# Neighbourhood attention of an encoder layer: weighing and the spread of reciprocals put into one run for each group of four items

**Profiler page.** One profiled execution on the slowest core, in us unless ns is written; L12 is line 12 of the kernel. 1 busy time (PEld: TensorE's weight loads), 2 busy tenths in 40 slices (PEclk: granted clock), 3 DMA queues, 4 the chain that ended last, 5 costly groups with the idle time before them and its releaser, 6 DMA issues.

```text
span 2085.4 us, 28974 instructions
## 1 busy us (share of the span) xinstructions
PE 2031.3 (97%) x9990; PEld 1623.2 (78%) x9990; DVE 1307.6 (63%) x1761; ACT 822.4 (39%) x1361; POOL 486.8 (23%) x339
## 2 busy tenths in 40 slices
PE   7999999999989999999999999999999999999996
PEld 6778887655667788788888888888888888887885
DVE  6799834888767855886665566556653543434546
ACT  6222212444467811363443344334433433424223
POOL 4112203666721134111122112211200100102101
PEclk9999999999999999999999999999999999999998
DMA  5151667411089241212211121211156544341103
GB/s 186 66 162 70 203 177 199 81 45 45 18 173 196 67 171 61 91 36 66 70 49 62 65 69 47 65 65 65 45 197 236 186 141 158 129 150 32 41 31 121
DMA packets 83264, 215.79 MB, mean 103 GB/s; under 512 B 26624, under 2 KB 27008, under 8 KB 83200
## 3 DMA queue, kind: packets, MB, share of 16 engines
q1 hardware_dynamic: 82336, 213.85, 33.4%
q10 hardware_dynamic: 864, 1.13, 0.1%
HBM read 156.75 MB, written 58.20 MB: 103 GB/s over the span
## 4 chain that ended last, share of the span: by engine, by line
PE 76%; DVE 9%; issue 7%; ACT 2%; POOL 2%; DMA 2%; SPq 1%; ACTq 0%; POOLq 0%; DVEq 0%
PE ps L326 22%; PE ps L328 22%; PE ps L327 22%; DVE qstd L748 2%; PE ps L1291 2%; POOL key_sum L1147 1%; DVE qt L761 1%; PE ps L1237 1%; DMA raw<-in_w 1%; PE ps L1325 1%; PE ps L1245 1%; DMA KLB<-qkl 1%; PE ps L1301 1%; DVE WL L322 1%; PE ps L1209 1%
## 5 line engine op out<-in xcount | busy, mean ns | idle before, releaser
L326 PE MATMUL ps<-NH,WH 128*128 128x512 f32 x840 | 334.3, 398 | 19.5 <-DVE WL L731 9.6
L327 PE MATMUL ps<-NL,WH 128*128 128x512 f32 x840 | 331.0, 394 | 0.0
L328 PE MATMUL ps<-NH,WL 128*128 128x512 f32 x840 | 330.9, 394 | 0.0
L2477 DVE TENSOR_TENSOR NL<-raw,NH 128x1024 fp32r<-128x1024 f32 x66 | 82.3, 1247 | 197.6 <-ACT NH L2330 197.6
L326 PE MATMUL ps<-NL,NH 128*128 128x512 f32 x528 | 205.9, 390 | 0.2
L326 PEld LDWEIGHTS ps<-NH,WH 128*128 128x128 f32 x840 | 160.2, 191 | 58.3 <-DVE NL L725 10.7
L327 PE MATMUL ps<-NH 128*128 128x512 f32 x528 | 205.5, 389 | 0.0
L328 PE MATMUL ps<-NL 128*128 128x512 f32 x528 | 205.4, 389 | 0.0
L326 PE MATMUL ps<-NH,AH 128*128 128x512 f32 x528 | 205.4, 389 | 0.0
L327 PE MATMUL ps<-NL,AH 128*128 128x512 f32 x528 | 205.4, 389 | 0.0
L328 PE MATMUL ps<-NH,AL 128*128 128x512 f32 x528 | 205.4, 389 | 0.0
(11 more groups left out here) (253 smaller groups left out, 4105.9 us busy)
## 6 DMA issues: line engine op xcount, KB each, us to landing
raw<-in_w SPq DMA_DIRECT2D x102, 512.0 KB, 3.4
A_raw<-in_wu SPq DMA_DIRECT2D x84, 256.0 KB, 2.6
act<-ca SPq DMA_DIRECT2D x22, 768.0 KB, 3.3
NH<-act SPq DMA_DIRECT2D x66, 256.0 KB, 3.4
xst<-in_xT SPq DMA_DIRECT2D x24, 256.0 KB, 3.6
H<-in_xT SPq DMA_DIRECT2D x8, 768.0 KB, 8.9
H<-hT SPq DMA_DIRECT2D x8, 768.0 KB, 6.4
out_yT<-H SPq DMA_DIRECT2D x24, 256.0 KB, 2.1
```

The lines of the kernel that those rows point to most:

```text
L326: nc.tensor.matmul(out, wh, xh, start=first, stop=False, skip_group_check=onto)
L327: nc.tensor.matmul(out, wh, xl, start=False, stop=False, skip_group_check=onto)
L328: return nc.tensor.matmul(out, wl, xh, start=False, stop=last, skip_group_check=onto)
L2477: nc.vector.tensor_tensor(NL[:, 2 * s:2 * s + 2, cols(g)], raw[:, s, :].rearrange("p (a n) -> p a n", a=2), NH[:, 2 * s:2 * s + 2, cols(g) ...
```

**Timings so far.**

- time, median of 3 runs: 2090.98 us (2089.92 to 2092.71)
- span of the profiled execution: 2085.4 us
- TensorE busy: 2031.3 us (97%)
- VectorE, ScalarE, GpSimd busy: 1307.6, 822.4, 486.8 us
- group B stage, 574 to 718 us: TensorE, VectorE, ScalarE, GpSimd busy: 136.0, 106.5, 103.1, 32.1 us
- same stage by the chain of waits: the last load of keys ahead of the third pair, issue to landing: 631.01 us, 13.53 us long; TensorE's next score matmul begins at 644.67 us

**Reference program.**

```python
def row_fn(args):
    r, r0, q_row = args
    k_strip = lax.dynamic_slice_in_dim(kg, r0, kh, axis=1)
    v_strip = lax.dynamic_slice_in_dim(vg, r0, kh, axis=1)
    ...
    sc = jnp.einsum('bqhd,bikhd->bhqik', q_row, k_strip) * scale + bias[None]
    sc = jnp.where(col_ok[None, None, :, None, :], sc, -jnp.inf)
    p = jax.nn.softmax(sc.reshape(b, h, GRID_W, kh * GRID_W), axis=-1)
    return jnp.einsum('bhqik,bikhd->bqhd', p, v_strip)
...
mixed = concat([rmsnorm(out_a, out_norm_a), rmsnorm(out_b, out_norm_b)])
h = h + mixed @ w_out
```

**Patch.** Weighing moves: the four items 4b to 4b+3 of a group, which were weighed two by two in the steps 4b+3 and 4b+5 with the reciprocals' spread in step 4b+4, are now all dealt with in step 4b+5: first the spread, then the first two items, then the last two, with nothing between. To hold the turned probabilities until then, `PF` has four pair buffers instead of two; the value buffers `VF` lie behind them. ScalarE's copy of the spread row moves a step later with it. VectorE's subtraction for the next stage (last pair, step 18) is moved behind the read-out in its step. The arithmetic, and the number of matmuls, are unchanged.

```diff
-        PF = nc.alloc_sbuf_tensor_at("PF", [P, 2, 3, 2 * P], F32, offset=probs_home)
-        VF = [nc.alloc_sbuf_tensor_at(f"VF{n}", [P, len(NA_LEFT), P], F32, offset=probs_home + (6 + 2 * n + 2 * (n > 2)) * KB) for n in range(VBLOCKS)]
+        PF = nc.alloc_sbuf_tensor_at("PF", [P, 4, 3, 2 * P], F32, offset=probs_home)
+        VF = [nc.alloc_sbuf_tensor_at(f"VF{n}", [P, len(NA_LEFT), P], F32, offset=probs_home + (12 + 2 * n) * KB) for n in range(VBLOCKS)]
...
-            return PF[:, (m // 2) % 2, 0:len(key_blocks(w)), cols(m % 2, P)]
+            return PF[:, (m // 2) % 4, 0:len(key_blocks(w)), cols(m % 2, P)]
...
                         mm = nc.tensor.matmul(ps[cols(half, DH), PVBANK_B[b % 2], cols((m // 2) % 2, P)], VF[first + kb][0:kn, (m + half) % 4, cols(s, DH)],
-                                              PF[0:kn, (m // 2) % 2, kb, cols(half, P)],
+                                              PF[0:kn, (m // 2) % 4, kb, cols(half, P)],
                                               start=kb == 0, stop=kb == len(key_blocks(w)) - 1)
                 return mm
 
-            def weigh_step(kind, p, m, before=None):
-
-                if m % 2 == 1:
-                    mm = weigh_both(p, (m - 3) // 4, m - 3, before)
-                    if m % 4 == 1:
-                        mm.then_inc(pv_done, 1)
+            def weigh_group(p, b):
+
+                norm_row("B", p, b)
+                weigh_both(p, b, 4 * b)
+                weigh_both(p, b, 4 * b + 2).then_inc(pv_done, 1)
...
-                if m >= 3:
-                    weigh_step(kind, p, m, before)
-                elif before == "B":
-                    weigh_step(before, p - 1, m + ITEMS)
-                if m % 4 == 0 and m:
-                    norm_row(kind, p, m // 4 - 1)
-                if m == 0 and before == "B":
-                    norm_row(before, p - 1, 5)
+                if m % 4 == 1 and m > 4:
+                    weigh_group(p, m // 4 - 1)
+                elif m == 1 and before == "B":
+                    weigh_group(p - 1, 5)
...
-                if m % 4 == 0 and m:
+                if m % 4 == 1 and m > 4:
                     spread_copy(p, m // 4 - 1)
-                if m == 0 and before == "B":
+                if m == 1 and before == "B":
                     spread_copy(p - 1, 5)
...
-                    if after is None and m == 18:
-                        dve.wait_ge(oh_hi, 1)
-                        ...
                     if after is None and m in (8, 12):
...
                 if over and own == "B":
                     out("B", *over)
+                if after is None and m == 18:
+                    dve.wait_ge(oh_hi, 1)
+                    ...
```

More of the change, by code:

```diff
@@ L1311, in norm_row, with weigh_both @@
                 mm.then_inc(r_rdy, 1)
-            def weigh_both(p, b, m, before):
+            def weigh_both(p, b, m):
                 s = b // 3
@@ L1422, in step @@
                 if i is None:
-                    if m == 0:
+                    if m == 1:
                         spread_copy(p - 1, 5)
@@ L1565, in step @@
                 if i is not None:
-                    if after is None and m == 18:
-                        dve.wait_ge(oh_hi, 1)
-                        k = FIRST_ORDER[0]
-                        nc.vector.tensor_tensor(NL[:, k, cols(0)], H[:, k, cols(0)], NH[:, k, cols(0)].bitcast(F32),
-                                                ALU.subtract).then_inc(oh_lo, 1)
                     if after is None and m in (8, 12):
@@ L1581, in step @@
                     out("B", *over)
+                if after is None and m == 18:
+                    dve.wait_ge(oh_hi, 1)
+                    k = FIRST_ORDER[0]
+                    nc.vector.tensor_tensor(NL[:, k, cols(0)], H[:, k, cols(0)], NH[:, k, cols(0)].bitcast(F32),
+                                        ALU.subtract).then_inc(oh_lo, 1)
                 if before == "A" and m == 0:
```

**Estimate beforehand.** It took TensorE to set the pace in the group B stage; gains of 1.3, 0.9, 3 and 3.5 us in the four pairs make 8.7 us, less 2.5 for unevenness 6.2 us, giving 2084.8 us, range 2078.5 to 2090.0 us.

**Effect.** Change in run time: +0.54%.

The changed kernel takes 2100.81 us, median of 8 runs, against 2089.74 us for the kernel before on the same chips: a ratio of 1.0054 with a 95% interval of 1.004 to 1.0068. It became slower by about 11 us; the forecast was 6 us faster.

The account below looks back on a forecast made before the run.

Parts of the forecast that it names:

- The gaps: Group B stage: TensorE's weight load idles 0.17 us at each run's begin or end; merging saves four, 0.68 us a group.
- Who sets the pace: Group B stage, last pair: TensorE sets the pace, busy 19.48 of 20 us, against VectorE 16.35 and ScalarE 16.03.
- The unevenness: Group B steps: one with 28 products, then three light ones, is less even than before; 2.5 us taken off the gain.
- The waits for keys: At two pair boundaries TensorE already waits for keys, 4.8 us in all; a faster TensorE only waits longer there.
- The other side: Three light steps: TensorE waits for VectorE and ScalarE, 0.4 us a group over its saving; about 2100 us; slower 0.07.
- the 16 us: Group B stage: 0.68 us saved a group, 16.3 us over 24 groups, if TensorE were the limit everywhere.

**Why the prediction was wrong.**

**The main cause.** The forecast was 2084.8 us and a gain; measured were 2100.8 us, 11 us more than before (2089.7 us). The merge puts the spread and all weighing of a group in a row, 1.9 us in which TensorE makes no scores, and in the three short steps behind it VectorE's read-out of the finished group, 0.87 us, stands ahead of the row extremum on which the next exponential, the next turn and so the next long run depend. By that chain items 4 to 20 of a pair, sixteen items in four groups, took 24.3 us instead of 22.2 us. With this read-out alone put one step later, and nothing else of the changed kernel altered, they took 22.2 us again, and the kernel 2092.9 us, 0.13% (0.02 to 0.25%) over the kernel before instead of 0.54%. One group between two long runs shortened from 6.14 to 5.30 us, by 0.84 us where 0.87 us of read-out had been moved. These figures are those of the second and third pair. In the first and the last pair the same edit left 0.8 and 0.95 us of the loss in items 4 to 20, and the cause of that is open; so is that of the 0.1 us which items 4 to 8 lost, with and without the edit.

**The gaps: right in kind, and right in size where TensorE led.** The prediction said that TensorE's weight load stands still for 0.17 us at each change between 128 and 64 columns, and that the merge saves four such gaps, 0.68 us a group. The rows for weighing by "issue" are gone from the changed kernel. With only the spread joined to the second weighing, two gaps fewer, the two groups of items 4 to 12 took 0.37 and 0.29 us less, for 0.34 us expected. It also read the whole "issue" row ahead of scores (11.8 us) as such gaps, but 4.5 us of it are one wait for keys; the sum did not use that row. The Trainium skill says in TensorEngine Tiling (Array Packing), Key Properties, that a change of the tiling mode drains TensorE; the trace agrees, with 0.17 us at each change.

**Who sets the pace: wrong.** The prediction read TensorE's 19.48 busy us of 20 as a lead, with VectorE and ScalarE at 80% (16.35 and 16.03 us). The lead was thin in the narrow groups, those of items 12 to 20, where only two key blocks are scored or weighed: joining the spread to the weighing, and nothing else, lengthened items 16 to 20 from 4.86 to 5.27 us, with no work added and one entry and one exit less. Nor does TensorE's busy time measure its work here. The same sixteen items of the third pair, first of the kernel before and then with the later read-out (us, then busy time of PE, PEld, DVE, ACT and POOL, clock, DMA share, GB/s):

```profile
650.51:672.68 22.17, 21.86 (x204) 17.20 (x202) 16.53 (x55) 15.99 (x48) 5.00 (x3) 1.00 0.71 189
...
654.45:676.68 22.23, 20.55 (x204) 17.19 (x202) 16.14 (x54) 15.74 (x46) 4.98 (x3) 1.00 0.67 171
```

With the same 204 matmuls, in the same time, the matmuls were busy for 1.3 us less, while the weight loads took the same 17.2 us; and by these TensorE led VectorE (16.53 us) by 0.7 us, not by 5.3. The Trainium skill says in Perfetto Trace Analysis, Identifying the Most-Contended Engine, that the busy share of matmuls is no good measure of how close TensorE is to its roofline, since they are pipelined, and takes the weight loads' share instead; the traces agree in that the loads' 17.2 us held where the matmuls' busy time did not.

**The unevenness: the term that failed.** 2.5 us were taken off for a step with a long run followed by three light ones, 0.1 us a group. (The run was put at 28 products; it has 16 matmuls, of which the weighing's twelve leave two records each, and no term of the sum used the count.) Measured, a group had 0.68 us less of gaps and yet took 0.52 us more (2.1 us over four groups), so by the difference unevenness cost 1.2 us a group. The reason given, two engines at 80% and only two items of lead, named the right thing, but the 2.5 us were worked out from no row. What counts is a path of waits: with a lead of two items VectorE ran dry for 2.09 us in one long run, and what it did first afterwards was not what the next run needed.

**The waits for keys: wrong way round.** The prediction had them grow, since TensorE would come earlier. In the trace they fell from 4.8 to 0.3 us, and that hid part of the loss: the first pair was 0.4 us shorter, and the second, third and fourth 2.2, 4.0 and 4.3 us longer. That they fell because TensorE came later is likely but not shown: two other orders, with the next scores made ahead of the run, had a longer stage still (152.4 and 155.6 us, against 148.8) and waited 7.3 and 6.6 us for keys.

**The other side.** The strongest way named for a slower kernel, TensorE waiting for VectorE and ScalarE in every group, 0.4 us more than it saves, at about 2100 us, is close to what happened, 0.52 us and 2100.8 us; only its longer waits for keys did not come. A time over 0.2% slower was given 7 chances in 100.

**What fell.** Other places of the buffers and the moved subtraction, tried alone, left the groups at 22.2 us and the ratio at 1.0005 (0.9996 to 1.0015). A lack of scores during the run is not by itself the cause either: with the next scores made ahead of the run VectorE hardly waited for them, but its read-out waited 20.8 us for the weighing, sixteen items took 23.6 us, and the kernel 2104.8 us. Value blocks wait longer (8.5 us against 1.9), but the groups without them lost the most. Items 0 to 4, which carry two of the blocks, went in the third pair from 5.84 us before to 6.97 us, and with the later read-out back to 5.85 us.

**What stays open.** The later read-out brings the middle groups back to their old length, not under it, although TensorE has 0.68 us less of gaps in each. Four further kernels were tried: scores ahead of the run with the later read-out (2106.4 us), the run ahead of its turn (2094.4 us), and a spread that no longer waits for the read-out (2090.7 us, and 2088.7 us with the run ahead of the turn). The first gave the run a newer row extremum to wait for, which itself stood behind the read-out; in the others sixteen items took between 22.0 and 22.7 us. Neither VectorE nor ScalarE is full: in two narrow groups of the kernel with the later read-out, 9.75 us, they were busy for 6.98 and 6.79 us, and TensorE's weight loads for 7.49 us. What stands in the place of the gaps are waits ahead of TensorE's turns: with the later read-out their weight loads idle for 10.7 us in the stage (4.6 us by exponentials, 6.1 us by "issue"), and with the freed spread for 10.9 us, against 1.4 us before. That a path of waits through the long run is what remains fits this, but no order removed it. Whether any order with a run that long regains the 16 us was not shown.

**What to carry to other kernels.**

When work of the leading engine is bunched to save switches, follow one lap of the schedule from bunch to bunch: what the next bunch waits for, and what the other engines do first when the bunch is over. Here a lead of two items did not cover a bunch of 1.9 us, and side work such as a read-out had to stand behind whatever the next bunch needs. An engine that is 80% busy on average may have no slack to offer: here VectorE idled during the bunch and was on the path after it. And a price for unevenness is worked out from such a lap, not taken as a small share of the saving.

**What the runs showed of the hardware.**

The 0.17 us that a weight load stands still at a change between 128 and 64 columns has the same size on the way in and on the way out. A float32 matmul of 64 columns leaves two records in the profile, a transposition one. In a long run these records start in pairs, 0.007 us apart, one pair every 0.10 us, and 24 of them end 1.48 us after the first began; full transpositions start 0.11 us apart, and three end 0.49 us after the first began. The waits for keys differed widely from trace to trace, from 0.3 us (the changed kernel) to 9.3 us (the buffers and the moved subtraction alone) in the stage, against 4.8 us before. That alone can move a run by several us, and is why groups away from the pairs' ends are the better ruler.
